# Level products of a gated recurrence cut in three parts, its last norm moved, and an expert stage's last pair of units without gathers

### Which function is being tuned?

```python
def expert_block(a):
    xb, e = a
    return (jax.nn.silu(xb @ w1[e]) * (xb @ w3[e])) @ w2[e]
```

```python
h = rmsnorm(x, pre_mix_g[l])
z = h @ w_in[l]
(g_q, g_k, g_v, g_o, a_low, sc_b, sc_c, sc_x, d_q, d_k, d_v) = jnp.split(z, split_points, axis=-1)
y_gla = gla_branch(g_q, g_k, g_v, g_o, a_low, w_alpha_up[l], b_alpha[l], gla_norm_g[l])
y_sc = sc_b * causal_dwconv(sc_c * sc_x, sc_conv_w[l])

def gla_branch(q, k, v, g, a_low, w_a_up, b_a, norm_g):
    ...
    rel = lc[..., :, None, :] - lc[..., None, :, :]
    decay = jnp.exp(jnp.where(causal[:, :, None], rel, -jnp.inf))
    scores = jnp.einsum('bhnid,bhnjd,bhnijd->bhnij', qc, kc, decay)
    o_intra = jnp.einsum('bhnij,bhnje->bhnie', scores, vc)
    ...
    o = o_intra + jnp.moveaxis(o_inter, 0, 2)
    o = rmsnorm(o, norm_g).reshape(B, S, GLA_V)
    return o * jax.nn.silu(g)
```

### Which lines change?

TensorE's `levels` issues a third of the slots at a call, and the calls stand between block products; each waits only for the level inputs that it reads. The means of tile 3 stand one step of the block products earlier than before, those of the other tiles behind the same step. On VectorE `add_then(2)` stands ahead of `assemble(1)`, the last norm and gate ahead of `add_first(7)`, and the last multiply of the convolution's output is cut in three inside `add_then`. In the expert stages the last pair of units stands outside the loop, and it gathers nothing and turns no further input.

```diff
-            def pair(p):
+            def pair(p, more=True):
                 for b in range(2):
-                    pool.wait_ge(x_turned, 2 * p + b + 2)
-                    gather(2 * p + b + 3, 1 - b)
+                    if more:
+                        pool.wait_ge(x_turned, 2 * p + b + 2)
+                        gather(2 * p + b + 3, 1 - b)
                     pool.wait_ge(y_out[b], 16 * (p + 1))
                     pool.wait_ge(y_moved, 2 * p + b + 1)
                     step(pool.tensor_copy(at_y[:, b:b + 1], scatter_at[:, ds(2 * p + b, 1)]))
@@
-            pair(n)
+            pair(n, more=False)
             for b in range(2):
                 pool.wait_ge(y_out[b], 16 * (n + 2))
-                pool.wait_ge(x_in[b], 16 * (n + 3 - b))
+                pool.wait_ge(x_in[b], 16 * (n + 2 - b))
@@
-            turn_x(0, 0)
-            n = pairs_of(dve)
-            with dve.Fori(0, n) as p:
+            def pair(p, more=True):
...
-                    turn_x(p + b, 1 - b)
+                    if more or b == 0:
+                        turn_x(p + b, 1 - b)
+
+            turn_x(0, 0)
+            n = dve.value_load(unit_end[0:1, 2 * NE + 1:2 * NE + 2], min_val=NE // 2 - 1, max_val=NU // 2 - 1)
+            with dve.Fori(0, n) as p:
+                pair(p)
+            pair(n, more=False)
@@
-            def levels(t):
-
-                pe.wait_ge(inputs, len(LEVELS) + 1)
-                if t:
+            def levels(t, part):
+
+                if t and part == 0:
                     pe.wait_ge(d_taken, t)
                 at = t * P
-                for slot in range(6):
+                for slot in range(2 * part, 2 * part + 2):
+                    pe.wait_ge(inputs, slot + 2 if slot < 5 else len(LEVELS) + 1)
                     for hh in range(2):
...
+                if part < 2:
+                    return
                 for b in range(2):
@@
-            pair(0, (2, 3))
-            for t in range(NLAT):
-                levels(t)
-                if t != 1:
-                    i = (1, None, 4, 6)[t]
-                    pair(i, (0, 1, 2, 3))
-                    weigh(t)
-                    pair(i + 1, (0, 1))
-                    means(t)
-                    if t:
-                        pair(i + 1, (2, 3))
-                else:
-                    pair(2, (2, 3))
-                    pair(3, (0, 1))
-                    weigh(1)
-                    pair(3, (2, 3))
-                    means(1)
+            pair(0, (2,))
+            levels(0, 0)
+            pair(0, (3,))
+            levels(0, 1)
+            pair(1, (0,))
+            levels(0, 2)
+            pair(1, (1, 2, 3))
+            weigh(0)
+            pair(2, (0,))
+            levels(1, 0)
+            pair(2, (1,))
+            means(0)
+            levels(1, 1)
+            pair(2, (2,))
+            levels(1, 2)
+            pair(2, (3,))
+            pair(3, (0, 1))
+            weigh(1)
+            pair(3, (2,))
+            levels(2, 0)
+            pair(3, (3,))
+            means(1)
+            levels(2, 1)
+            pair(4, (0,))
+            levels(2, 2)
+            pair(4, (1, 2, 3))
+            weigh(2)
+            pair(5, (0,))
+            levels(3, 0)
+            pair(5, (1,))
+            means(2)
+            levels(3, 1)
+            pair(5, (2,))
+            levels(3, 2)
+            pair(5, (3,))
+            pair(6, (0, 1, 2, 3))
+            weigh(3)
+            pair(7, (0,))
+            means(3)
+            pair(7, (1, 2, 3))
@@
-            def add_then(i):
+            def add_then(i, out=False):
...
                 q += 1
+                if out:
+                    at = 2 * i - 8
+                    dve.tensor_tensor(yT[:, at], yT[:, at], z[:, 0], ALU.mult)
+                    dve.tensor_tensor(yT[:, at + 1, then], yT[:, at + 1, then], z[:, 1, then], ALU.mult)
...
+                if out:
+                    step(dve.tensor_tensor(yT[:, at + 1, first], yT[:, at + 1, first], z[:, 1, first], ALU.mult))
@@
             gate(0)
+            add_then(2)
             assemble(1)
-            add_then(2)
@@
             add_then(6)
             conv_out(6)
-            add_first(7)
             norm(3)
             gate(3)
-            add_then(7)
-            conv_out(7)
+            add_first(7)
+            add_then(7, out=True)
```

### What did one profiled run look like?

One profiled execution on the slowest core, in us unless ns is written; L12 is line 12 of the kernel. 1 busy time (PEld: TensorE's weight loads), 2 busy tenths in 40 slices (PEclk: granted clock), 3 DMA queues, 4 the chain that ended last, 5 costly groups with the idle time before them and its releaser, 6 DMA issues. The chain is left out here.

```text
span 3230.2 us, 55956 instructions
## 1 busy us (share of the span) xinstructions
PE 2811.5 (87%) x22887; PEld 1852.6 (57%) x22887; DVE 1449.6 (45%) x2921; ACT 779.1 (24%) x1490; POOL 411.5 (13%) x658
## 2 busy tenths in 40 slices
PE   7999999888776799998867663999999999999999
PEld 3556756544433445755433331478888776588843
DVE  3665768221111443646111113767754553365551
ACT  2224741112111423630211112421213231211100
POOL 0000220333332000121322221100000100100000
PEclk8999999999999899999988887999999999999999
DMA  8923033999999652045999998212221112323337
GB/s 334 356 103 109 1 140 137 399 415 427 427 426 404 226 130 90 2 184 216 392 426 427 427 426 332 90 54 87 79 84 73 53 62 85 102 79 102 108 132 271
DMA packets 190277, 679.42 MB, mean 210 GB/s; under 512 B 52958, under 2 KB 94414, under 8 KB 166022
## 3 DMA queue, kind: packets, MB, share of 16 engines
q1 hardware_dynamic: 178174, 655.56, 52.2%
q0 software_dynamic: 11808, 21.03, 1.7%
q10 hardware_dynamic: 104, 0.10, 0.0%
HBM read 653.89 MB, written 33.98 MB: 213 GB/s over the span
## 5 line engine op out<-in xcount | busy, mean ns | idle before, releaser
L2366 DVE TENSOR_TENSOR na_bias<-na_bias,pH 128x128 f32<-128x128 f32 x54 | 15.5, 288 | 386.3 <-ACT na_bias L2349 386.3
L2366 DVE TENSOR_TENSOR room<-room,pH 128x128 f32<-128x128 f32 x64 | 18.5, 288 | 376.9 <-ACT room L2349 376.9
L2329 PE MATMUL pH<-room 128*32 128x256 f32 x1856 | 113.0, 398 | 24.7 <-DMA room<-in_moe_w 24.7
L2329 PE MATMUL pH<-w,na_bias 128*32 128x256 f32 x1472 | 95.1, 416 | 40.9 <-DMA w<-in_moe_w 40.9
L2329 PE MATMUL pH<-room,na_bias 128*32 128x256 f32 x1472 | 95.2, 417 | 40.0 <-DMA room<-in_moe_w 40.0
L1583 PE MATMUL pT<-ident,early 128*128 128x128 f32 x672 | 112.1, 286 | 14.3 <-ACT early L1713 4.5
L1549 PE MATMUL pS<-room 64*128 64x256 f32 (+1 forms) x816 | 107.9, 394 | 7.5 <-ACT early L1702 4.1
L2329 PE MATMUL pH<-w,room 128*32 128x256 f32 x1728 | 103.0, 392 | 11.0 <-DMA w<-in_moe_w 11.0
L2329 PEld LDWEIGHTS pH<-room 128*32 128x32 f32 x1856 | 62.4, 115 | 70.4 <-issue 34.1
L1583 PEld LDWEIGHTS pT<-ident,early 128*128 128x128 f32 x672 | 73.1, 142 | 48.0 <-issue 27.0
L2329 PEld LDWEIGHTS pH<-w,na_bias 128*32 128x32 f32 x1472 | 50.7, 120 | 82.9 <-issue 58.3
(11 more groups left out here) (741 smaller groups left out, 5976.1 us busy)
## 6 DMA issues: line engine op xcount, KB each, us to landing
w<-in_moe_w SPq DMA_DIRECT2D x92, 2048.0 KB, 52.2
room<-in_moe_w SPq DMA_DIRECT2D x48, 2048.0 KB
early<-in_moe_w SPq DMA_DIRECT2D x32, 2048.0 KB
mw<-in_mod_w SPq DMA_DIRECT2D x24, 2048.0 KB, 10.2
ring<-in_w_ff_down SPq DMA_DIRECT2D x33, 1024.0 KB, 4.9
ring<-in_w_in SPq DMA_DIRECT2D x15, 2048.0 KB, 7.9
turned_rows<-in_moe_w SPq DMA_DIRECT2D x8, 2048.0 KB, 39.0
na_bias<-in_moe_w SPq DMA_DIRECT2D x8, 2048.0 KB, 48.6
```

The costliest lines, as they stand in the source:

```text
L2329: last = pe.matmul(pH[strip(s), 0:2 * P].rearrange("p (j n) -> p j n", j=2), xT[:, k, :], slot_of(g, "w13", b)[:, :, k, s * P:(s + 1) * P] ...
L2366: dve.tensor_tensor(hh[:], hs[:], pH[:, P:2 * P], ALU.mult).then_inc(gated, 1)
```

### How long did it take before?

| | |
|---|---|
| median of 3 runs | 3237.22 us (3233.67 to 3241.1) |
| the profiled execution | 3232.05 us, its span 3230.2 us |
| busy share of the span | PE 87%, VectorE 45%, ScalarE 24%, GpSimd 13% |
| recurrence, from its first level products to its last product | 2100.66 to 2222 us |
| granted clock in the 6 to 7 us behind the level products of tiles 0, 1, 2, 3 | 0.82, 1.00, 0.76, 0.77 |

### What did the forecast say?

TensorE was taken to pace the recurrence, with VectorE keeping up. The terms 8.4 + 4.3 + 1.3 + 6.6 = 20.6 us, less a little for stops that stay, gave 3219 us, range 3211 to 3229.

### Faster or slower?

The kernel now needs 0.63% less time.

| | before | after |
|---|---|---|
| median of 5 runs | 3237.22 us (3233.67 to 3241.1) | 3217.23 us (3213.18 to 3220.05) |
| the profiled execution | 3232.05 us, span 3230.2 us | 3213.18 us, span 3211.4 us |

The ratio is 0.9937, with a 95% interval of 0.9922 to 0.9952: the changed kernel is 20 us faster (15 to 25 us).

A forecast was written before the change was run, and what follows sets the result against it.

The forecast's parts named there:

- the stops: Level products, tiles 0, 2 and 3: TensorE idle 1.79, 4.42 and 2.18 us after about 180 products; cutting removes 8.4 us.
- these stops are instruction fetch: Level products: idle time with only "issue" to wait for, read as instructions consumed faster than they are fetched.
- The low clock behind the stops: First block product behind each stop: clock 0.76 against 1.00; slow starts lose about 1.3, 1.6 and 1.4 us, 4.3 recovered.
- The two terms, 12.7 us: Recurrence: 8.4 us from all three stops going plus 4.3 us from the low clock behind them going.
- The room on VectorE: Recurrence: the waits on VectorE's sums have room in the new order.
- strongest way to a slower kernel: Recurrence: stops move elsewhere, TensorE waits for VectorE before weighing, 2 to 4 us per tile; 3244 us; slower given 0.03.
- The end of the stage: Recurrence's end: VectorE works 3.2 us past the last product; norm ahead and last multiply in pieces save 1.3 us.
- the last term: Expert stages' last pair: without two gathers GpSimd's last scatter ends near 1982.0, not 1985.36; 3.3 us each, 6.6 in two.

### Why was the prediction right, and where a step missed?

The forecast was 20.6 us in four terms (8.4 for the stops, 4.3 for the low clock behind them, 1.3 at the end of the stage, 6.6 in two expert stages), shaded to 3219 us; measured were 3217.23 us. The largest cause was right, one term failed, and the forecast came out near for reasons that are partly luck.

**The main cause is that the cut removed the waits of TensorE for its own instructions.** In one run of 216 short matmuls per tile the engine stood still for 1.79, 4.42 and 2.18 us in three of four tiles, in the middle of the run and with no semaphore wait there. With the cut in three parts made alone (and the two steps of VectorE's program swapped that go with it), the kernel took 10.6 us less (3225.53 against 3236.17 us), and the recurrence from the key transposes to the last product took 122.79 us, as in the changed kernel, against 134.54 before. With the run put back in one piece and the rest of the change kept, the stops came back at 1.95, 4.13 and 1.92 us and the stretch took 134.11 us. The forecast put the stops behind about 180 of the 216 products; that is so in tile 3 (178) and near it in tile 0 (170), but in tile 2 it was 155.

**That these stops are instruction fetch** was read from the word "issue" alone when it was forecast. It is supported now: in three kernels with the products in one run, a 16 KB packet of the instruction queue starts 2.3 to 2.6 us ahead of the resumption at each of nine stops, and with the 2 MB load of weights from memory moved away from the level products of tile 2 the stop there fell from 4.42 to 2.22 us. Most of that did not reach the kernel's time, which with the loads moved was 3235.21 against 3236.17 us, a difference within the noise. In a run without a stop, the 216 products of tile 1 before took 2.35 us (2128.26 to 2130.61), 10.9 ns for a pair of weight load and matmul; between the parts now stand block products of about 1.8 us for 8 matmuls, in which few instructions are used. That the fetch catches up there fits the stops' going; it was not measured by itself. The Trainium skill, page "Runtime: NRT & Kernel Launch", section "Instruction fetch mechanics", describes a FIFO refilled in 16 KiB blocks by a DMA queue of the sequencer's own, and calls the crossing of a block mostly hidden. The trace agrees on the packets (16 KB on queue q8); on the hiding the measurement decides: in short products 1.8 to 4.4 us of it stood in the open.

**The low clock behind the stops** was forecast to go with them, and did: 0.52 to 0.59 in the first block product behind each stop before, 1.00 in every such stretch with the cut, and 0.56 to 0.62 again in those block products when only the loads were moved. Tile 1 before had the whole run of short matmuls without a stop, and kept 1.00 behind it; so the small products alone did not lower the clock, and the standing still had a part in it. It isn't enough by itself either: a gap of 3.74 us at the end of the stage, behind ordinary block products, left the clock at 1.00 in the kernel before.

**The two terms, 12.7 us, measured 11.75.** Beginning to beginning, the level products and the first block product took 3.5, 6.7 and 4.1 us more in tiles 0, 2 and 3 than in tile 1 before, 14.4 us in all: I had left out 1.7 us of short matmuls that ran slowly behind the stops. Against that stands the price of the cut, which the forecast put at nothing: 14.4 us of 134.54 would leave 120.15, and it took 122.79, 2.6 us more. Its parts are in the rows. In tile 0 the three parts take 0.68, 0.69 and 1.29 us, 2.66 together where one run took 2.35, and a block product next to short ones takes 0.1 us more on each such side.

**The room on VectorE** was there. The forecast's strongest way to a slower kernel was that TensorE would wait for VectorE ahead of weighing; in the new order it has no idle time there in any tile.

**The end of the stage** was sized at 1.3 us and gave 1.9: the gap ahead of the next stage is 1.83 us against 3.74, and 1.84 also when the level products were back in one run, so it belongs to the moved norm and means and the cut multiply, which were not tried apart. VectorE ends 1.28 us behind the last product, where it ended 3.19 us behind it before.

**The step that failed is the last term: 3.3 us at the end of an expert stage, "in each of two stages 6.6 us".** In the second stage, where the 3.3 us were read, the time from the last result to the next stage fell from 6.95 to 4.25 us, by 2.7; two other profiles with the gathers read 7.33 and 7.50 us and one without 4.02 us, so the size was right within 2.7 to 3.5 us. For the first stage the same number was taken without reading its end. There the last result came 5.4 us behind the beginning of the last pair of units (1047.21 to 1052.63 us), against 1.3 us in the second stage (1979.14 to 1980.43 us). So the gathers were over before the result was there, and GpSimd still waited 0.15 us for it; without them it waited 4.05 us, and the time from the last result to the next stage went from 4.17 to 3.98 us. Both stages together gave 2.9 us in the two profiles, 3.7 less than forecast.

**What covered it** is partly spread. The parts that I can name make 11.75 + 1.9 + 2.7 + 0.2 = 16.6 us of 18.8 us between the two profiled spans, 4 less than the 20.6 of the forecast. The remaining 2.2 us lie in stretches whose code is the same, and such stretches differ between profiles by as much: from the start to the last result of the second expert stage it was 1980.4 to 1983.8 us in the five profiles of this study, and from the next stage to the end 1004.3, 1002.6, 1006.0, 1006.5 and 1007.7 us. The interval of the result (15 to 25 us) holds 16.6. The forecast also took 2.4 us off its own sum for stops that might stay, and none stayed. So the nearness of 3219 to 3217.23 is luck to that degree.

Left open: whether two parts would do as well as three, which was not tried. Why tile 1 has no stop is answered only by reading: its instruction packet starts 1.8 us into the run and 0.5 us before its end, where in tiles 0 and 3 it starts 1.1 and 1.4 us in and TensorE stands still 0.5 to 0.6 us later; so the run was over when its stop was due.

### What carries over to other kernels?

Where many very short instructions of one engine stand in a row, and a profile shows idle time of "issue" in their middle with no wait, spread them between long ones that have to run anyway: here it cost 2.6 us for eight cuts, some 0.3 us each, and took away 14.4 us of stops and low clock. If the run can't be cut, look at the large loads beside it: the stop of 4.42 us fell to 2.22 us with the load moved, though the kernel's time did not fall clear of the noise. And a saving read at the end of one stage holds for its twin only if the twin's end waits for the same thing.

### What did the runs show of the hardware that I had not expected?

- The instruction packet starts later beside a 2 MB weight load: in tile 2 it was 3.6 us from the beginning of the run to the packet's start with the load, 1.1 us without.
- The stops fall behind the same number of matmuls (170 in tile 0, 155 in tile 2, 178 in tile 3) in all three kernels that have the products in one run, with and without DMA traffic.
- A gap of 3.7 us of TensorE at the end of the stage left the next stage's clock at 1.00 in the kernel before, but at 0.69 with the cut alone and at 0.67 with the loads moved, where the first 16 matmuls took 5.24 and 5.38 us instead of 3.69. So the same gap can cost 1.5 to 1.7 us more or nothing; each of these is one profile, and what decides it is not shown. In the changed kernel the gap is 1.8 us and the clock stayed at 1.00.
